# The ends of the delta rule, of the output stages and the opening of the experts, in smaller and earlier steps

### What does this kernel compute?

```python
def _deltanet(hn, hcn, n_rows, w_in, conv_w, a_log, dt_bias, o_norm_g, w_out, ctx_out):
    ...
    o_f, _ = _gated_delta_chunked(k, v, beta[:, 0], g[:, 0], sc_f, q)
    o_b, _ = _gated_delta_chunked(_rev(k), _rev(v), _rev(beta[:, 1]), _rev(g[:, 1]), sc_b, _rev(q))
    y = _gated_out(o_f + _rev(o_b), gate, o_norm_g, w_out)    # norm of each head, times gate, @ w_out
...
        x = x + (g_mix * mixed).astype(x.dtype)               # mixed = heads @ w_out
        h = (rmsnorm(x, norm_ffn_g[layer]) * (1.0 + sc_ffn) + sh_ffn).astype(x.dtype)
...
def hierarchical_moe(h, w_grp, b_grp, w_exp, b_exp, w_gate, w_up, w_down):
    grp_logits = (t @ w_grp + b_grp).astype(jnp.float32)
    g_idx = jnp.argmax(grp_logits, axis=-1)
    exp_logits = (t @ w_exp + b_exp).astype(jnp.float32).reshape(-1, N_GROUPS, EXPERTS_PER_GROUP)
    top_logit, top_idx = lax.top_k(in_grp, TOP_K)
    ...
        hid = jax.nn.silu(jnp.einsum('td,edf->tef', t, w_gate[sl])) * jnp.einsum('td,edf->tef', t, w_up[sl])
        y = y + jnp.einsum('tef,efd->td', hid * combine[:, sl, None], w_down[sl])
```

### What was edited?

In the output stages the second tile's last 512 columns become two products of 256, each with an add and a sum of squares of its own, and the norm of the second tile is formed in two parts (of every eight neighbouring columns the first four, then the last four), so that the first flip needs the first part only. In the two layers' output stages the first tile's router logits and the high parts of the normed rows (and the first tile's low part) move here from the experts' stage. The two tail stages that flip form the second tile's norm in the same two parts.

In the delta rule the last two groups no longer form and add the state's update (`kd`, `ds`, `sg`, `s`). The sums and the gate for the first four heads are formed by VectorE while the last group is under way, those of the last four behind it, and the product with norm and gate is one operation for each head; `dn_gate` as a stage is gone. The weights of the output stage are asked for once TensorE is through.

In the experts' opening the rank product is two matmuls of 8 columns, its halves added on VectorE; the ten selections become one comparison of 1280 elements; `lo(0, "A")` stands behind it, the fills of VectorE stand ahead of the rest of the softmax chain, and the first expert product no longer waits for the last six fills to be copied.

```diff
@@ -440,21 +440,30 @@
-        def out_norm_stage(tag, rows, rT, first, gain, tmp, pool, mods, sc, sh, dest, A, sq, HN):
+        def out_norm_stage(tag, rows, rT, first, gain, tmp, pool, mods, sc, sh, dest, A, sq, HN, split=None, logits=None):
...
-            def cols(s):
-                return slice(s * CW, (s + 1) * CW)
+            def cols(t, s):
+                if t == 0 or s == 0:
+                    return slice(s * CW, (s + 1) * CW)
+                return slice(CW, CW + CW // 2) if s == "a" else slice(CW + CW // 2, D)
+
+            def sums(t, s):
+                if (t, s) == (1, "a"):
+                    return PS[:, 4, 0:CW // 2]
+                return PS[:, 4 + 2 * t + s, 0:CW if t == 0 or s == 0 else CW // 2]
...
-                    ring_wait(e, first + s)
+                    at = cols(t, s)
+                    n = first + at.start // CW
+                    ring_wait(e, n)
                     for k in range(KC):
-                        ins = nc.tensor.matmul(PS[:, 4 + 2 * t + s, :], rT[:, k, t * P:(t + 1) * P], slot(first + s)[:, k, :],
+                        ins = nc.tensor.matmul(sums(t, s), rT[:, k, t * P:(t + 1) * P],
+                                               slot(n)[:, k, at.start % CW:at.start % CW + at.stop - at.start],
                                                start=(k == 0), stop=(k == KC - 1))
...
@@ -485,9 +497,16 @@
                 dv_s.wait(e, ("hn", 0))
                 flip(HN, 0, 0, "hT")
                 flip(HN, 0, 1, "hT")
+                dv_s.wait(e, ("x", 0, 0))
+                product(1, "a")
                 product(1, 1)
+                if logits:
+                    dv_s.wait(e, ("ev", 0, 0))
+                    ac_s.wait(e, ("ev", 0, 1))
+                    logits(e, 0)
+                dv_s.wait(e, ("hn", 1, 0))
+                flip(HN, 1, 0, "hT")
                 dv_s.wait(e, ("hn", 1))
-                flip(HN, 1, 0, "hT")
                 flip(HN, 1, 1, "hT")
                 return pe_s
...
@@ -510,14 +529,24 @@
 
                 def second_half(t):
+                    half = 4 + t
+                    if t == 1:
+                        squares(t, "a")
+                        ac_s.mark(A_.activation(sm[:, 7:8], sm[:, 6:7], ACT.Identity, bias=sm[:, half:half + 1], scale=1.0 / D),
+                                  ("half", "a"))
+                        half = 7
                     squares(t, 1)
-                    ac_s.wait(e, ("half", t))
-                    ac_s.mark(A_.activation(sm[:, 8 + t:9 + t], sm[:, 2 * t + 1:2 * t + 2], ACT.Sqrt, bias=sm[:, 4 + t:5 + t],
+                    ac_s.wait(e, ("half", "a" if t else 0))
+                    ac_s.mark(A_.activation(sm[:, 8 + t:9 + t], sm[:, 2 * t + 1:2 * t + 2], ACT.Sqrt, bias=sm[:, half:half + 1],
                                             scale=1.0 / D), ("rt", t))
...
+                def high(t):
+                    if split:
+                        dv_s.wait(e, ("hn", t))
+                        ac_s.mark(A_.copy(split[0][:, 0, t], HN[:, t]), ("high", t))
...
@@ -526,7 +555,9 @@
                 ac_s.wait(e, ("rt", 0))
                 first_half(1)
                 out(0)
+                high(0)
                 second_half(1)
+                high(1)
                 out(1)
                 return ac_s
 
...
@@ -538,16 +569,27 @@
+                    c(V_.tensor_tensor(HN[:, t, at], X[:, t, at], A[:, at], ALU.mult))
 
                 def norm(t):
                     ac_s.wait(e, ("rt", t))
                     c(V_.reciprocal(sm[:, 16 + t:17 + t], sm[:, 8 + t:9 + t]))
-                    dv_s.mark(V_.scalar_tensor_tensor(HN[:, t, :], HN[:, t, :], sm[:, 16 + t:17 + t], sh, ALU.mult, ALU.add), ("hn", t))
+                    if t == 0:
+                        dv_s.mark(V_.scalar_tensor_tensor(HN[:, t, :], HN[:, t, :], sm[:, 16 + t:17 + t], sh, ALU.mult, ALU.add),
+                                  ("hn", t))
+                        return
+                    rows4 = HN[:, t, :].rearrange("p (c k) -> p c k", k=KC)
+                    sh4 = sh.rearrange("p (c k) -> p c k", k=KC)
+                    for g in range(2):
+                        v = rows4[:, :, 4 * g:4 * g + 4]
+                        dv_s.mark(V_.scalar_tensor_tensor(v, v, sm[:, 16 + t:17 + t], sh4[:, :, 4 * g:4 * g + 4], ALU.mult, ALU.add),
+                                  ("hn", t) if g else ("hn", t, 0))
 
                 def out(t):
...
@@ -562,8 +604,12 @@
                 norm(0)
                 add(1, 0)
                 out(0)
+                add(1, "a")
                 add(1, 1)
                 norm(1)
+                if split:
+                    ac_s.wait(e, ("high", 0))
+                    dv_s.mark(V_.tensor_tensor(split[0][:, 1, 0], HN[:, 0], split[1][:, 0, 0], ALU.subtract), ("low", 0))
                 out(1)
...
@@ -1027,6 +1073,9 @@
         def with_x(gi):
             return groups[gi][0] >= 2
 
+        def goes_on(gi):
+            return groups[gi][0] < 3
...
@@ -1242,6 +1300,8 @@
                             mm(wide(d, "o")[:, h, :], B[f"qg{gi % 2}"][:, h, :], state[:, d, heads(gi), :][:, h, :], stop=False)
                             ins = mm(wide(d, "o")[:, h, :], B[f"qa{gi % 2}"][:, h, :], B["vn"][:, h, :], start=False)
                         dl_pe[d].mark(ins, (gi, "o"))
+                    if not goes_on(gi):
+                        continue
                     for h in range(HG):
                         ins = mm(wide(d, "ds")[:, h, :], buf[d]["kd"][:, h, :], buf[d]["vn"][:, h, :])
...
@@ -1321,14 +1381,29 @@
                 square(gi, 1)
                 scaled(gi, "vb", Vrow, beta)
                 square(gi, 2)
-                scaled(gi, "kd", Krow, ekd)
+                if goes_on(gi):
+                    scaled(gi, "kd", Krow, ekd)
                 square(gi, 3)
                 square(gi, 4)
                 if n < NGROUP:
                     start_q(n)
                 evacuate(gi, "Tb", half)
+                if gi == NGROUP - 1:
+                    A.activation(sm[:, 144:145], eps_col, ACT.Sqrt)
                 evacuate(gi, "wT", None)
                 evacuate(gi, "vn", None)
+
+            def root(hs, name):
+                ng_ac.mark(A.activation(ng_sum[:, :, hs], ng_sum[:, :, hs], ACT.Sqrt, bias=eps_col, scale=1.0 / P), name)
+            ng_dv.wait(e, "ss0")
+            root(slice(0, HG), "rt0")
+            dl_dv[0].wait(e, (NGROUP - 1, "o"))
+            t = tile(0, NGROUP - 1)
+            for h in range(HG, DN_H):
+                c(A.activation(buf[1]["kd"][:, h - HG, :], O[:, t, h, :], ACT.Square, accum_out=ng_sum[:, t, h:h + 1]))
+            ng_dv.wait(e, "ss1")
+            root(slice(HG, DN_H), "rt1")
+            e.wait_ge(ng_ac.sem, ng_ac.n)
             e.wait_ge(dl_ac[0].sem, dl_ac[0].n)
             return dl_ac[1]
...
@@ -1430,6 +1509,31 @@
                         else:
                             ins = V.tensor_tensor(o, o, wide(d, "o"), ALU.add)
                         dl_dv[d].mark(ins, (gi, "o"))
+            gates = gate.rearrange("p t (h d) -> p t h d", h=DN_H)
+
+            def first_sums():
+                for d in range(2):
+                    dl_dv[d].wait(e, (NGROUP - 2, "o"))
+                for t, x in enumerate(("DT", "Araw")):
+                    ins = V.tensor_tensor(buf[1][x], O[:, t, 0:HG, :], O[:, t, 0:HG, :], ALU.mult)
+                c(ins)
+                for t, x in enumerate(("DT", "Araw")):
+                    ins = V.tensor_reduce(ng_sum[:, t, 0:HG], buf[1][x], AX, ALU.add)
+                ng_dv.mark(ins, "ss0")
+                e.wait_ge(s_ng, 16)
+                g4 = gate.rearrange("p t (h d) -> p (t h) d", h=DN_H)
+                c(V.tensor_tensor(g4, g4, bc(ngb, 1, NT * DN_H), ALU.mult))
+
+            def root(hs, name):
+                ng_ac.wait(e, name)
+                c(V.reciprocal(ng_sum[:, :, hs], ng_sum[:, :, hs]))
+
+            def gated(hs):
+                for t in range(NT):
+                    for h in range(hs.start, hs.stop):
+                        ins = V.scalar_tensor_tensor(gates[:, t, h, :], O[:, t, h, :], ng_sum[:, t, h:h + 1], gates[:, t, h, :],
+                                                     ALU.mult, ALU.mult)
+                return ins
             for n, m in cap.items():
                 V.tensor_scalar(m, MASK[n], 1.0, 1000.0, ALU.subtract, ALU.mult)
             for u in range(2):
@@ -1472,12 +1576,21 @@
                 inverse(gi)
                 if more:
                     between(n)
+                else:
+                    first_sums()
                 recurrence(gi)
+            root(slice(0, HG), "rt0")
+            t = tile(1, NGROUP - 1)
+            dl_dv[1].wait(e, (NGROUP - 1, "o"))
+            c(V.tensor_tensor(buf[1]["DT"], O[:, t, HG:, :], O[:, t, HG:, :], ALU.mult))
+            ng_dv.mark(V.tensor_reduce(ng_sum[:, t, HG:], buf[1]["DT"], AX, ALU.add), "ss1")
+            gated(slice(0, HG))
```

(139 more changed lines are left out.)

41 lines of the change are left out of this document (16 added, 25 removed).

### What did one profiled run look like?

How to read it: one execution, slowest core, us unless ns; L and a number is a source line. 1 busy time by engine, 2 the same in 40 slices (tenths; PEclk the granted TensorE clock), 3 DMA queues, 4 the chain that set the end, 5 groups by cost and what they waited for, 6 DMA issues and landing times. The chain is left out here.

```text
span 2705.6 us, 46538 instructions
## 1 busy us (share of the span) xinstructions
PE 2507.8 (93%) x18674; PEld 2100.1 (78%) x18674; DVE 1879.8 (69%) x2726; ACT 1346.6 (50%) x1920; POOL 35.3 (1%) x67
## 2 busy tenths in 40 slices
PE   5999999798799999999999798899999698899997
PEld 3885999765469999999999696678888585788885
DVE  3676676638996666666666665488888665688886
ACT  3553443211484444444444453377776453577774
POOL 1000000000000000000000100000000100000000
PEclk8999999989799999999999898799999798899998
DMA  7235000156786665666566740399997621599994
GB/s 290 94 126 187 3 3 2 67 207 220 249 283 198 187 187 186 186 186 187 185 188 186 259 182 13 125 374 363 363 362 285 242 110 66 205 370 364 363 363 169
DMA packets 132278, 553.74 MB, mean 205 GB/s; under 512 B 11351, under 2 KB 13575, under 8 KB 106775
## 3 DMA queue, kind: packets, MB, share of 16 engines
q1 hardware_dynamic: 127966, 536.00, 55.2%
q0 software_dynamic: 4160, 15.56, 1.7%
HBM read 549.36 MB, written 2.16 MB: 204 GB/s over the span
## 5 line engine op out<-in xcount | busy, mean ns | idle before, releaser
L254 PE MATMUL PS<-over,over 128*128 128x512 f32 (+1 forms) x3040 | 1059.3, 348 | 30.7 <-DVE over L742 8.4
L255 PE MATMUL PS<-over,over 128*128 128x512 f32 (+1 forms) x3040 | 1050.5, 346 | 0.0
L256 PE MATMUL PS<-over,over 128*128 128x512 f32 (+1 forms) x3040 | 1049.5, 345 | 0.0
L254 PEld LDWEIGHTS PS<-over,over 128*128 128x128 f32 x3040 | 579.9, 191 | 102.6 <-issue 17.1
L256 PEld LDWEIGHTS PS<-over,over 128*128 128x128 f32 x3040 | 578.8, 190 | 69.9
L255 PEld LDWEIGHTS PS<-over,over 128*128 128x128 f32 x3040 | 579.8, 191 | 66.4 <-issue 0.5
L3054 DVE TENSOR_TENSOR over<-ring,over 128x2048 fp32r<-128x2048 f32 x240 | 548.7, 2291 | 78.9 <-ACT over L2995 78.1
L2995 ACT CAST over<-ring 128x2048 fp32r<-128x2048 f32 x240 | 457.4, 1913 | 38.6 <-PE PS L256 36.0
L1949 DVE TENSOR_TENSOR over<-ring,over 128x1024 fp32r<-128x1024 f32 x256 | 312.9, 1223 | 109.1 <-ACT over L1945 109.1
L1945 ACT CAST over<-ring 128x1024 fp32r<-128x1024 f32 x256 | 267.5, 1046 | 179.2 <-PE PS L256 176.8
L1958 ACT ACTIVATE ring<-PS 128x256 f32<-128x256 f32 x128 | 49.2, 384 | 230.2 <-PE PS L256 230.2
(11 more groups left out here) (467 smaller groups left out, 2438.8 us busy)
## 6 DMA issues: line engine op xcount, KB each, us to landing
ring<-in_w_gate SPq DMA_DIRECT2D x80, 1024.0 KB, 5.1
ring<-in_w_up SPq DMA_DIRECT2D x80, 1024.0 KB, 7.4
ring<-in_w_down SPq DMA_DIRECT2D x80, 1024.0 KB, 8.1
ring<-in_mod_w SPq DMA_DIRECT2D x64, 1024.0 KB, 5.9
ring<-in_peer_u SPq DMA_DIRECT2D x128, 512.0 KB, 3.5
ring<-in_peer_v SPq DMA_DIRECT2D x128, 512.0 KB, 4.1
ring<-in_w_in SPq DMA_DIRECT2D x12, 2048.0 KB, 9.1
ring<-in_dn_w SPq DMA_DIRECT2D x8, 2048.0 KB, 8.3
```

Source lines behind the costliest of these rows:

```text
L254: nc.tensor.matmul(out, lhs[0], rhs[0], start=start, stop=False)
L255: nc.tensor.matmul(out, lhs[0], rhs[1], start=False, stop=False)
L256: return nc.tensor.matmul(out, lhs[1], rhs[0], start=False, stop=stop)
```

### How fast was the old version?

| | us |
|---|---|
| time, median of 3 runs | 2712.32 (2710.44 to 2715.93) |
| the profiled execution | 2707.38 |
| its span | 2705.6 |
| mean granted clock of TensorE | 0.95 |
| PE busy | 2507.8 (93%) |
| PE weight loads busy | 2100.1 (78%) |
| VectorE busy | 1879.8 (69%) |
| ScalarE busy | 1346.6 (50%) |

### What was expected?

No engine is full where the change acts: short VectorE and ScalarE chains set the time while TensorE waits. Delta end 11, output stages and tails 3.7 and experts' opening 15.6 sum to 30.3 us, to 2682 us, between 2674 and 2692.

### Did it help?

| | before | after |
|---|---|---|
| time, median of 4 runs each, us | 2713.53 (2710.44 to 2715.93) | 2677.94 (2676.09 to 2682.09) |
| the profiled execution: time, span | 2707.38, 2705.6 | 2682.09, 2680.3 |
| mean granted clock | 0.95 | 0.95 |
| PE busy, VectorE busy, ScalarE busy | 2507.8, 1879.8, 1346.6 | 2504.7, 1874.8, 1347.0 |

A forecast was written before the change was run, and what follows sets the result against it.

The forecast's parts named there:

- Delta end: Delta rule's end: 15.2 us from second direction's output to flips shrink, saving 8.3, plus 2.7 from dropped products; 11 us.
- the dropped products ahead of the second output: Delta rule's last two groups: four of twelve matmuls go, 0.9 us a direction, three times ahead of the wait; 2.7 us.
- Output stages and tails: Three output stages and two flipping tails: less work behind the last product, flips after half a norm; 3.7 us together.
- the moved router product: Two layers' output stages: half the router product stands in the flips' way, so about 0.7 us is gained, not 1.3.
- Experts' opening: Experts' opening, both layers: fills start 6.8 us earlier, about 1 more from fills no longer behind the softmax chain; 15.6 us.
- half of the logits: Experts' opening, each layer: half of 7.04 us of router product goes ahead into the output stage.
- the rank: Experts' opening, each layer: the rank product shrinks from 2.3 to 0.6 us.
- the selections and the steps before them: Experts' opening, each layer: ten selections (2.6 us) and the steps before become six operations of about 2.4 us in all.
- the other order of the fills: Experts' opening, each layer: VectorE's fills no longer stand behind the softmax chain; about 1 us.
- The rival, a half clock that takes the gain back: Expert products behind the opening run at half clock for some 70 us, giving back 35, to 2717 us; slower: chance 0.02.

### Why was the prediction right, and which of its terms were mis-sized?

The kernel became 35.6 us faster by the medians, to 2677.9 us; 30.3 us less, 2682 us, had been forecast. A second comparison of the same two kernels gave 30.1 us, so part of the distance between 35.6 and 30.3 is scatter. The main cause is that TensorE waits less in three kinds of places, and that nothing behind them takes it back: it waited 197.8 us of the profiled execution before and 175.6 after. By the stages of the traces the gain is 11 us at the delta rule's end (296.7 to 285.7 us, means of three traces each), 16 us in the two experts' stages (393.5 and 395.2 us, means of four traces with the old opening, to 386.2 and 386.2), and 4 to 5 us in output stages and tails, together 31 to 32. Each part put into the kernel by itself gave what it gives in the whole: 9.5 us (delta's end), 15.6 (experts' opening) and 4.1 (output stages and tails), in sum 29.1 by the medians, and the whole 30.1 beside them. The intervals are about 0.2% wide to each side, so an interaction of 5 us either way isn't excluded.

- *Delta end, 11 us forecast.* Right: 11 measured. The sum let the whole stretch between second output and flips shrink from 15.2 to 6.9 us and it measured 6.8, but it did not see that part of this came from the dropped update of the state. With only that update dropped the stage lost 5.5 us, 2.5 of them in that stretch, since the update's four VectorE operations stood ahead of the adds of the outputs; the gate's new form gives the other 5.5. For the dropped products ahead of the second output 2.7 us were added, and it did come 2.6 us earlier (281.5 to 278.9 us into the stage, leaving out the trace whose last group ran partly at the half clock).
- *A condition that the forecast didn't price.* The first weights of the output stage land 7.5 us after they are asked for, and their product starts 3.5 us behind the flips. After the change they are asked for at 524.58 us, land at 532.14 and are used at 534.84. Asked for at the flips (531.36) instead, they would have held the product up by some 4 us; that is an estimate from these rows, no run tried it.
- *Output stages and tails, 3.7 us forecast.* Mis-sized, 4 to 5 measured. From the start of the last multiply to the end of the stage it was 6.78 us in each of the three output stages and is 5.3 to 5.5 now, some 1.3 us less (5.97 already in three of the fifteen stages with the old end, at a higher granted clock), and each tail is 0.5 us shorter, 4.9 in sum; the three whole stages, which also vary by themselves from trace to trace, went from 117.8 us in the mean (115.6 to 119.7) to 114.9. The term that failed is the some 0.6 us by which the moved router product was to hold up the flips in each layer. Half of 7.04 us was put for that product, but that row ran at a granted clock of 0.50. In its new place, right behind the stage's products, it has the full clock (1.00) and takes 1.87 us, and it is over 1.26 us before the flips start.
- *Experts' opening, 15.6 us forecast.* 16.3 measured, and that close only because two errors cancel. The fills (the products that gather each group's tokens) start 6.15 us earlier in each layer, where 6.8 were forecast: 3.4 for half of the logits (3.5 forecast), 1.3 for the rank (1.7) and 1.5 for the selections and the steps before them (1.6). With rank and selections alone they started 2.8 us earlier. One comparison of 1280 elements takes 1.49 us where ten operations of 128 took 2.5. The Trainium skill, "VectorE: DVE Perf Modes", section "The TRN2 errata — SBUF-src ops pay a fixed extra latency per instruction", gives an fp32 `tensor_tensor` add of N elements (N+151)/0.96 ns; by it 1280 elements are 1.49 us and 512 are 0.69. Both rows agree, though the first is a comparison and not an add. From the fills' start to the first expert product another 0.8 us a layer went (1 forecast for the other order of the fills, which no run changed alone), and 1.2 us a layer came behind the first expert product, which was not forecast: the last section has where.
- *The rival, a half clock that takes the gain back.* It was priced at 35 us. The opening of the last layer stayed at a granted clock of 0.62 (0.61 before), and the 18 us behind it had 0.91 (1.00 before), but no more than that: from the first product to the stage's end all six stages with the whole new opening took 366.9 to 367.3 us (366.6 to 369.5 with the old one).

The step that carried the forecast was to sum only rows of the chain that ends each stage, and to check that the stage behind is bound by TensorE: with 278.94 of 280 us busy, the 7 us by which the first expert product came earlier were all still there at the end of the stage.

### What carries over to other kernels?

Where a stage ends in a chain of short operations, look first for work in it that nothing reads (here the last state update, half of the delta's gain) and for work that fits into another engine's wait one stage earlier. Price a moved matmul by the clock of its new place, not of its old one. When one trace is to give a term of 1 or 2 us, compare the same unchanged stage in several traces first: unchanged stages differed here by up to 4.1 us (the first layer's mixer stage, 41.1 to 45.2 us). And see that a request for data moves ahead with the chain that it feeds.

### What was not expected of the hardware?

The clock's level changes in an unchanged stretch from one execution to the next: the delta's last group took 12.45 us in one trace (granted clock 0.88) and 11.03 in three others (1.00). Near the end of the experts there are two levels too. In all six stages with the whole new opening the last 144 of the 1440 expert products took 36.1 to 36.2 us at a granted clock of 1.00; in eight of the ten stages with the old opening, or with only rank and selection changed, they took 37.7 at 0.95, and in the other two 36.1. It goes together with the opening: where the granted clock of the first 18 us behind the first expert product was 0.91, the end ran at 1.00 in eight of nine stages, and where it was 1.00, in none of seven. Windows of the last expert products, the kernel before and after (columns: stretch, us, busy us of PE, PEld, DVE, ACT, POOL, PEclk, DMA share, GB/s):

```profile
2675.00:2685.00 10.00, 7.92 (x29) 6.17 (x28) 3.11 (x3) 2.55 (x3) 0.00 (x0) 0.83 0.00 0
```

```profile
2650.00:2660.00 10.00, 7.92 (x36) 6.36 (x35) 3.11 (x3) 2.55 (x3) 0.00 (x0) 1.00 0.01 2
```

For the same busy time 29 matmuls passed at 0.83 and 36 at the full clock. That is the unforecast microsecond behind the opening: from the first expert product to the stage's end the eight stages with 36.1 or 36.2 us took 366.6 to 367.3 us, the eight with 37.7 took 368.4 to 369.5. Why the clock falls there more rarely with the new opening was not tried and stays open.
